# Differential attention: the weighted values computed with queries on the partitions, head norms by sums along the free axis, four transposes a head

**Trace summary.** One profiled execution on the slowest core, in us unless ns is written; L12 is line 12 of the kernel. 1 busy time (PEld: TensorE's weight loads), 2 busy tenths in 40 slices (PEclk: granted clock), 3 DMA queues, 4 the chain that ended last, 5 costly groups with the idle time before them and its releaser, 6 DMA issues.

```text
span 4066.2 us, 52151 instructions
## 1 busy us (share of the span) xinstructions
PE 3758.4 (92%) x19667; PEld 3124.5 (77%) x19667; DVE 1823.3 (45%) x2051; ACT 1221.3 (30%) x1849; POOL 1490.7 (37%) x619
## 2 busy tenths in 40 slices
PE   8888899999998999989998989998999877889998
PEld 8776799999975788868886768886888655567886
DVE  2552235446354554442336542335234599634224
ACT  3532232223134222232223432223222322533222
POOL 3221134444320344434444044444444423034444
PEclk9998899999997899999999999999999988999999
DMA  3110022222210122212222012222222211022222
GB/s 145 59 63 31 32 73 83 89 89 93 75 51 1 62 94 98 93 68 97 94 98 78 27 68 95 96 97 74 94 97 98 73 52 62 1 83 72 94 93 83
DMA packets 85400, 307.72 MB, mean 76 GB/s; under 512 B 9456, under 2 KB 9712, under 8 KB 85104
## 3 DMA queue, kind: packets, MB, share of 16 engines
q1 hardware_dynamic: 84816, 304.28, 21.5%
q10 hardware_dynamic: 416, 1.05, 0.1%
HBM read 303.19 MB, written 2.10 MB: 75 GB/s over the span
## 4 chain that ended last, share of the span: by engine, by line
issue 43%; PE 39%; POOL 15%; DVE 2%; POOLq 0%; DVEq 0%; ACT 0%; ACTq 0%
PE psum L308 36%; POOL w_lo L279 13%; POOL resid L703 2%; DVE square_sum L486 1%; PE psum L1652 1%; PE psum L1616 0%; DVE arena L926 0%; PE psum L523 0%; PE psum L1636 0%; PE psum L516 0%; DVE y_lo L914 0%; POOLq L278 0%; DVE arena L924 0%; DVEq L925 0%; POOLq L235 0%
## 5 line engine op out<-in xcount | busy, mean ns | idle before, releaser
L279 POOL TENSOR_TENSOR w_lo<-w_raw,w_hi 128x1024 fp32r<-128x1024 f32 x567 | 1421.8, 2508 | 2516.6 <-ACT w_hi L272 2516.6
L272 ACT ACTIVATE w_hi<-w_raw 128x1024 fp32r<-128x1024 f32 x567 | 600.4, 1059 | 2106.4 <-PE psum L308 2082.7
L308 PE MATMUL psum<-x_hi,w_hi 128*128 128x512 f32 (+1 forms) x2936 | 991.8, 364 | 75.2 <-POOL w_lo L279 73.7
L308 PE MATMUL psum<-x_lo,w_hi 128*128 128x512 f32 (+1 forms) x2936 | 987.6, 363 | 0.0
L308 PE MATMUL psum<-x_hi,w_lo 128*128 128x512 f32 (+1 forms) x2936 | 982.7, 361 | 0.0
L308 PE MATMUL psum<-y_hi,w_hi 128*128 128x264 f32 (+1 forms) x2528 | 735.3, 336 | 41.1 <-DVE arena L1064 18.8
L308 PE MATMUL psum<-y_lo,w_hi 128*128 128x264 f32 (+1 forms) x2528 | 736.1, 337 | 0.0
L308 PE MATMUL psum<-y_hi,w_lo 128*128 128x264 f32 (+1 forms) x2528 | 733.2, 336 | 0.0
L308 PEld LDWEIGHTS psum<-x_hi,w_hi 128*128 128x128 f32 x2936 | 528.7, 190 | 182.1 <-POOL w_lo L279 88.0
L308 PEld LDWEIGHTS psum<-x_lo,w_hi 128*128 128x128 f32 x2936 | 526.4, 190 | 88.3 <-issue 1.4
L308 PEld LDWEIGHTS psum<-x_hi,w_lo 128*128 128x128 f32 x2936 | 527.3, 191 | 86.5
(11 more groups left out here) (384 smaller groups left out, 3091.7 us busy)
## 6 DMA issues: line engine op xcount, KB each, us to landing
w_raw<-in_weights SPq DMA_DIRECT2D x567, 512.0 KB, 3.2
resid<-in_xT SPq DMA_DIRECT2D x8, 264.0 KB, 7.5
out_dram<-resid SPq DMA_DIRECT2D x8, 256.0 KB, 2.0
arena<-in_lru_w SPq DMA_DIRECT2D x1, 1024.0 KB, 9.9
rope_sb<-in_rope SPq DMA_DIRECT2D x1, 528.0 KB, 11.4
mats<-in_mats SPq DMA_DIRECT2D x1, 512.0 KB, 10.1
rope_sb<-in_rope ACTq DMA_DIRECT2D x1, 512.0 KB, 3.7
arena<-in_pool_inv ACTq DMA_DIRECT2D x1, 512.0 KB, 4.4
```

The source lines that it names most:

```text
L272: nc.scalar.activation(WH[:, (n + c) % 2, :], RAW[:, (n + c) % 4, :], ACT.Copy).then_inc(high_ready, 1)
L279: nc.gpsimd.tensor_tensor(WL[:, (n + c) % 2, :], RAW[:, (n + c) % 4, :], WH[:, (n + c) % 2, :], ALU.subtract).then_inc(low_ready, 1)
L308: last = mm(o[:, a, :], wt[:, ws, k * P:k * P + P], x[:, k, a * (w // banks):(a + 1) * (w // banks)], start=(k == 0 and p == 0), stop=(k = ...
```

**Old kernel.**

| what | before |
|---|---|
| median of 3 runs | 4063.26 us |
| profiled execution: own time / span | 4067.98 us / 4066.2 us |
| busy share of the span: PE, PEld (weight loads), DVE, ACT, POOL (GpSimd) | 92%, 77%, 45%, 30%, 37% |
| mean granted TensorE clock | 0.951 |
| first scores of differential attention start | 1180.53 us |
| last copy of values from PSUM starts | 1295.80 us |
| sums over partitions (64 short matmuls) | 13.81 us from 1297.21 us |

**Reference program.**

```python
def _diff_attend(qb, q_pos, kh, vh, k_pos, lam):
    """qb: (B,H,2,Lq,d), kh: (B,H,2,Lk,d), vh: (B,H,Lk,dv)."""
    s = jnp.einsum('bhcqd,bhckd->bhcqk', qb, kh)
    mask = k_pos[None, :] <= q_pos[:, None]
    p = jax.nn.softmax(jnp.where(mask, s, -jnp.inf), axis=-1)
    pd = p[:, :, 0] - lam * p[:, :, 1]
    return jnp.einsum('bhqk,bhkv->bhqv', pd, vh)

def _diff_attn(hn, w_in, lam_vecs, subln, w_out, lambda_init):
...
    o = jnp.concatenate([o_meta, o_rest], axis=2)
    o = o * lax.rsqrt(jnp.mean(o * o, axis=-1, keepdims=True) + EPS) * subln.astype(f32)
    o = o * (1.0 - lambda_init)
    o = o.transpose(0, 2, 1, 3).reshape(bsz, t_all, C_HEADS * C_V_DIM).astype(hn.dtype)
    return o @ w_out
```

**Modification.** The values are now multiplied unit by unit (`values`), right behind the transposes of the next unit, with the transposed map as the stationary operand: queries come out on the partitions and the head's 128 channels along the free axis. ACT then takes the squares of a head with a running sum along the free axis, inside the unit loop; there are no sums over partitions and no matmuls that spread the reciprocals any more. After the loop each head is scaled by its reciprocals (half by ACT, half by DVE), transposed back by four PE transposes into one PSUM bank, and split from PSUM into high (ACT) and low (DVE) with the norm's gain. For the fourth unit of each head the transpose of the meta keys waits until ACT has copied the other transposes out of the bank. The product with `c_out` waits for the last low part before it starts; before, its first tile took each part as it came.

```diff
--- before.py
+++ after.py
@@ -193,7 +193,7 @@
             "ml_gate", "ml_abs", "ml_m", "ml_em", "ml_tr", "ml_col", "ml_vt", "ml_vc", "ml_bc", "ml_bcc",
             "ml_s", "ml_dg", "ml_d", "ml_p", "ml_pv", "ml_h", "ml_sig", "ml_rc", "ml_og",
             "c_lam", "c_lex", "c_mask", "c_rot", "c_rope", "c_vt", "c_vc", "c_s", "c_mx", "c_e", "c_pd", "c_pt",
-            "c_ptc", "c_pv", "c_o",
+            "c_ptc", "c_pv", "c_o", "c_ss", "c_dev", "c_sq", "c_root", "c_onl", "c_onh", "c_ot",
             "e_pool", "e_pm", "e_dup", "e_kd", "e_rot", "e_rope", "e_vt", "e_vc", "e_mask", "e_s", "e_mx", "e_e", "e_sk",
             "e_pt", "e_ptc", "e_ptd", "e_pv", "e_o", "e_ot", "inv_loaded",
             "o_dt", "o_ab", "o_tr", "o_cv", "o_si", "o_xt", "o_xc", "o_cb", "o_cc", "o_xs", "o_of", "o_oe", "o_bc",
@@ -439,7 +439,7 @@
             READY_AT[name] = ready
             at += size
 
-            if not (name.startswith(("mlp0_", "mlp1_", "ffn")) or name in ("e_attn", "o_g")):
+            if not (name.startswith(("mlp0_", "mlp1_", "ffn")) or name in ("ch", "e_attn", "o_g")):
                 ready += size
 
         def split_end(name):
@@ -1281,6 +1281,11 @@
         QT = T2 // P
         C_UNITS = [(h, i) for h in range(C_HEADS) for i in range(QT)]
         T_BANK, O_BANK = 6, 7
+        C_SS, C_DEV, C_ROOT = (COL[:, 32 * i:32 * i + 32] for i in range(3))
+
+        def transposed(n):
+
+            return n + 1 + (n + 1) // QT
 
         def score_pairs(n):
 
@@ -1379,42 +1384,56 @@
                     last = mm(G[:, bank, t0 - k0:t0 - k0 + P], ident_b[:, :], mask_b[:, :], start=False, stop=True)
                 last.then_inc(st["c_s"], 1)
 
-            def head_values(h):
-
-                pe.wait_ge(st["c_ptc"], QT * (h + 1))
-                mm(G[:, O_BANK, :], VT_META[0:META, P * h:P * h + P], PT_META[:, :], start=True, stop=False)
-                for b in range(QT):
-                    last = mm(G[:, O_BANK, P * b:T2], VT[:, b, P * h:P * h + P], PT[:, b, P * b:T2],
-                              start=False, stop=(b == QT - 1))
-                last.then_inc(st["c_pv"], 1)
+            def values(n):
+
+                h, i = C_UNITS[n]
+                pe.wait_ge(st["c_ptc"], transposed(n))
+                if i == 0 and h:
+
+                    pe.wait_ge(st["c_o"], h)
+                out = G[:, O_BANK, P * i:P * i + P]
+                mm(out, PT_META[:, P * i:P * i + P], VT_META[0:META, P * h:P * h + P], start=True, stop=False)
+                for b in range(i + 1):
+                    last = mm(out, PT[:, b, P * i:P * i + P], VT[:, b, P * h:P * h + P], start=False, stop=(b == i))
+                if i == QT - 1:
+                    last.then_inc(st["c_pv"], 1)
 
             scores(0)
             scores(1)
             for n, (h, i) in enumerate(C_UNITS):
                 if n + 2 < len(C_UNITS):
                     scores(n + 2)
-                if i == 0 and h:
-                    head_values(h - 1)
                 pe.wait_ge(st["c_pd"], n + 1)
                 if n:
 
-                    pe.wait_ge(st["c_ptc"], n)
+                    pe.wait_ge(st["c_ptc"], transposed(n - 1))
                 e = E0[n % 2]
                 for b in range(i + 1):
                     k0 = META + P * b
-                    nc.tensor.transpose(G[:, T_BANK, P * b:P * b + P], e[:, k0:k0 + P], ident[:, :])
+                    last = nc.tensor.transpose(G[:, T_BANK, P * b:P * b + P], e[:, k0:k0 + P], ident[:, :])
                 if i < 3:
-                    to = G[0:META, T_BANK, 384:512]
-                else:
-                    to = G[0:META, O_BANK, 0:P]
-                    if h:
-
-                        pe.wait_ge(st["c_o"], h)
-                nc.tensor.transpose(to, e[:, 0:META], ident[:, :]).then_inc(st["c_pt"], 1)
-            head_values(C_HEADS - 1)
-            heads_pe(pe, C_HEADS, 1, 8, A_HEADS, T2)
+                    last = nc.tensor.transpose(G[0:META, T_BANK, 384:512], e[:, 0:META], ident[:, :])
+                last.then_inc(st["c_pt"], 1)
+                if n:
+                    values(n - 1)
+                if i == 3:
+
+                    pe.wait_ge(st["c_ptc"], transposed(n) - 1)
+                    nc.tensor.transpose(G[0:META, T_BANK, 384:512], e[:, 0:META], ident[:, :]).then_inc(st["c_pt"], 1)
+            values(len(C_UNITS) - 1)
+
+            for h in range(C_HEADS):
+                pe.wait_ge(st["c_onl"], h + 1)
+                pe.wait_ge(st["c_onh"], h + 1)
+                if h >= 4:
+
+                    pe.wait_ge(h_low, SPLIT_AT["ch"][0] + h - 3)
+                for i in range(QT):
+                    last = nc.tensor.transpose(G[:, h % 4, P * i:P * i + P], QA[:, h, P * i:P * i + P], ident[:, :])
+                last.then_inc(st["c_ot"], 1)
             pe.wait_ge(psum_free, CHUNKS["c_out"] + 4)
-            product(pe, CHUNKS["c_out"], 8, YH, YL, parts=SPLIT_AT["ch"][0])
+            pe.wait_ge(h_low, split_end("ch"))
+            product(pe, CHUNKS["c_out"], 8, YH, YL, follow=True)
 
         def diff_act(act):
             first_act(act, "mix1", CHUNKS["cq"])
@@ -1440,20 +1459,49 @@
                                                 bias=NEGM[n % 2][:, c:c + 1], accum_out=total)
                 last.then_inc(st["c_e"], 1)
 
+            def squares(h):
+
+                act.drain()
+                act.wait_ge(st["c_o"], h + 1)
+                for i in range(QT):
+                    last = nc.scalar.activation(RS[:, P * i:P * i + P], QA[:, h, P * i:P * i + P], ACT.Square,
+                                                accum_out=C_SS[:, QT * h + i:QT * h + i + 1])
+                last.then_inc(st["c_ss"], 1)
+
             exponents(0)
             for n, (h, i) in enumerate(C_UNITS):
                 if n + 1 < len(C_UNITS):
                     exponents(n + 1)
-                if i == 0 and h:
+                if h and i < 3:
 
                     act.wait_ge(st["c_pv"], h)
-                act.wait_ge(st["c_pt"], n + 1)
-                nc.scalar.activation(PT[:, 0:i + 1, P * i:P * i + P],
-                                     G[:, T_BANK, 0:P * i + P].rearrange("p (j m) -> p j m", m=P), ACT.Copy)
-                src = G[0:META, T_BANK, 384:512] if i < 3 else G[0:META, O_BANK, 0:P]
-                nc.scalar.activation(PT_META[:, P * i:P * i + P], src, ACT.Copy).then_inc(st["c_ptc"], 1)
-            act.wait_ge(st["c_o"], C_HEADS)
-            heads_act(act, "ch", QA, C_HEADS, 1, 8, A_HEADS, YH, T2)
+                act.wait_ge(st["c_pt"], transposed(n) - (i == 3))
+                last = nc.scalar.activation(PT[:, 0:i + 1, P * i:P * i + P],
+                                            G[:, T_BANK, 0:P * i + P].rearrange("p (j m) -> p j m", m=P), ACT.Copy)
+                if i == 3:
+                    last.then_inc(st["c_ptc"], 1)
+                    act.wait_ge(st["c_pt"], transposed(n))
+                nc.scalar.activation(PT_META[:, P * i:P * i + P], G[0:META, T_BANK, 384:512],
+                                     ACT.Copy).then_inc(st["c_ptc"], 1)
+                if i == 2 and h:
+                    squares(h - 1)
+            squares(C_HEADS - 1)
+            act.wait_ge(st["c_dev"], 1)
+            nc.scalar.activation(C_DEV, C_DEV, ACT.Sqrt).then_inc(st["c_sq"], 1)
+            act.wait_ge(st["c_root"], 1)
+
+            def scaled(h):
+                for i in range(2):
+                    last = nc.scalar.activation(QA[:, h, P * i:P * i + P], QA[:, h, P * i:P * i + P], ACT.Copy,
+                                                scale=C_ROOT[:, QT * h + i:QT * h + i + 1])
+                last.then_inc(st["c_onl"], 1)
+
+            scaled(0)
+            for h in range(C_HEADS):
+                if h + 1 < C_HEADS:
+                    scaled(h + 1)
+                act.wait_ge(st["c_ot"], h + 1)
+                nc.scalar.activation(YH[:, h, 0:T2], G[:, h % 4, :], ACT.Copy, scale=GAIN_C).then_inc(h_high, 1)
             tail_act(act, CHUNKS["c_out"], "mlp1", resid(True), T2, True)
 
         def diff_dve(dve):
@@ -1522,7 +1570,24 @@
             dve.drain()
             ts(SUM0, SUM0, EPS, None, ALU.mult)
             dve.drain()
-            heads_dve(dve, "ch", QA, C_HEADS, 1, C_V, [GAIN_C] * C_HEADS, 8, A_HEADS, YH, YL, T2, floor=SUM0)
+            dve.wait_ge(st["c_ss"], C_HEADS)
+            stt(C_DEV, C_SS, 1.0 / C_V, SUM0, ALU.mult, ALU.add).then_inc(st["c_dev"], 1)
+            dve.wait_ge(st["c_sq"], 1)
+            nc.vector.reciprocal(C_ROOT, C_DEV)
+            dve.drain()
+            dve.sem_inc(st["c_root"], 1)
+
+            def scaled(h):
+                o = QA[:, h, 2 * P:4 * P].rearrange("p (j m) -> p j m", m=P)
+                r = C_ROOT[:, QT * h + 2:QT * h + 4].rearrange("p (j m) -> p j m", m=1)
+                tt(o, o, r.broadcast_to([P, 2, P]), ALU.mult).then_inc(st["c_onh"], 1)
+
+            scaled(0)
+            for h in range(C_HEADS):
+                if h + 1 < C_HEADS:
+                    scaled(h + 1)
```

(2 more changed lines are left out.)

**After the run.** The kernel needs nearly the same time, 0.39% less.

The changed kernel takes 4049.98 us (median of 6 runs, 4044.12 to 4054.03) against 4064.26 us before (6 runs): ratio 0.9961, 95% interval 0.9949 to 0.9973, so 14.3 us are gone, small but clear of the noise. The profiled execution took 4049.67 us, its span is 4047.9 us, and the mean granted clock is 0.953.

The account below looks back on a forecast made before the run. The stretch from first scores to output product was taken as a chain across PE, ACT and DVE, so savings pass to the end: tail 24 plus loop 20 make 44 us, so 4019 us; predicted 4020 us, range 4004 to 4038.

Parts of the forecast that it names:

- The tail: From the last head's value matmuls to the output product: 41.0 us become about 17 us, saving 24 us.
- the loop: Loop over the heads: 40 us of DVE idle time go, 20 us come back through added work, leaving 20 us of gain.
- 40 of DVE's 47.1 idle us ahead of the copies can go: In the loop, ahead of eight value copies: value work moves behind the next unit's transposes, so 40 us of idle go.
- PE's value work hardly changes: In the loop: PE's value matmuls keep nearly their cost and only move behind the next unit's transposes; no separate size given.
- a nearly full PE: In the loop: with squares and the split meta transpose, a nearly full PE was to give 20 us back.
- Squares on ACT give back 8 x 1.5 us: In the loop: squares on ACT cost 8 x 1.5 us, part of the 20 us given back.
- The split transpose of the meta keys: In the loop: splitting the meta transpose costs 8 x 0.5 us, part of the 20 us given back.
- The clock: In the loop: TensorE stays at 0.5, eight heads take 149 instead of 115 us, kernel about 4073 us; slower: chance 0.04.

**Why the prediction was wrong: the tail came as forecast, the loop did not.**

The main cause of the measured gain is the tail. From the last copy of values to the output product it went from 41.0 to 18.1 us, a saving of 22.9 us; the forecast had 24. The loop over the 32 units gave 6.6 us of it back (115.3 to 121.9), where the forecast had 20 us of gain. That is most of the miss, 26.6 of 30 us: 4020 us with a range of 4004 to 4038 were forecast, 4049.98 us were measured. The main cause of the loop's miss is that the copy of a head's values still waited for the head's last value matmul, with TensorE at half clock for more of the loop: with the copy one unit later, and ACT's wait for that matmul taken away, the kernel took 4028.22 us.

**The tail: right.** The forecast replaced sums over partitions and spreading matmuls by a chain of copy, squares, table load, root, and a pipe over eight heads, for about 17 us; 18.1 us were measured, the same in every kernel with the new tail.

**"40 of DVE's 47.1 idle us ahead of the copies can go": this step failed.** The step held that values multiplied behind the next unit's transposes would no longer keep DVE waiting. After the change 40.0 us of idle time stand there still. Cutting the values in four moved three quarters of the calls forward, but a copy takes a whole head, and the head's last values come on PE behind the next head's first transposes; DVE's queue stands still until then, and ACT is held by the same matmul. With the copy one unit later and ACT's wait for that matmul taken away, the idle time ahead of the copies fell to 6.9 us and the loop to 99.3 us. So the place of the copy, with ACT's wait, decides whether the idle time goes, and not the cutting of the values. What the waits were worth is less than their length: a head at full clock fell from 12.16 to 11.10 us, 8.5 us in eight heads, and the other 14 us of the loop went with the clock (0.90 instead of 0.77). PE was then busy for 10.37 us of a head. Against the 11.96 us of before, even PE without a single wait would save 1.6 us a head, 13 us in all, so at full clock 40 us were never there to be won: PE's own work stood behind most of the idle time.

**"PE's value work hardly changes": wrong.** Multiplied in the old place, fourteen matmuls of 128 columns a head took PE 4.57 us at full clock, and the five wide ones 3.31 us. That is 1.26 us a head, 10 us in eight; the forecast had left about 4 us for a nearly full PE.

**"Squares on ACT give back 8 x 1.5 us": too large.** With the old value matmuls and the squares in the loop, a head at full clock took 12.48 instead of 11.96 us: 0.52 us a head, 4.2 us in all. The split transpose of the meta keys (0.5 us a head in the forecast) wasn't measured by itself.

Put together at full clock, a head goes from 11.96 us by +0.52 (squares) and +1.26 (form) to 13.74. That is a sum: with fourteen narrow matmuls in the old place no head ran wholly at full clock, and one took 14.33 us at a clock of 0.88. The new place with its split transpose brings it down to the measured 12.16, that is about 1.6 us by difference, where 5 us had been forecast. So at full clock the loop as a whole gained nothing: +0.2 us a head.

**The clock: named as the strongest way to a slower kernel, in part what happened.** Eight heads of 12.16 us are 97 us, but the loop took 121.9. With PE's waits ahead of the second and third unit's transposes filled by 16 small matmuls a head and all else the same, the loop took 99.6 us, its mean clock rose from 0.77 to 0.98, and the kernel went from 4049.98 to 4029.88 us. So the stretches at half clock (1.2 GHz) behind these waits cost the changed kernel some 20 us, shown by that run. The loop before had them too, at a mean clock of 0.81: eight heads of 11.96 us are 96 us, and it took 115.3. The change left such waits in place and spent a little more of the loop at half clock; of the 6.6 us that the loop lost, 1.6 are eight heads' 0.20 us at full clock, and the other 5 go with the clock (0.77 for 0.81). The forecast took its idle time and its durations from a loop that was partly at half clock, as if the two were apart.

The Trainium skill's page "TensorE: Matmul & The Clock Gate", section "HAM oscillation — how this bites in real kernels", tells of a kernel whose loop sends TensorE back to the lower clock in every iteration by waiting for data between bursts of matmuls. By that rule, the trace agrees in part, with waits for DVE in place of DMA: 0.77 with the waits, 0.98 with them filled. It differs in two points, and there the measurement decides: on the page each wait is longer than the burst of matmuls before it, and here the two waits of a full-clock head are 1.57 us of 12.16; and the clock did not fall in every head.

What stays open: the same waits stand in every head, and the clock didn't fall in each; in the changed kernel two heads in a row, from 1232.47 to 1256.79 us, went without a fall, with waits of 1.31 and 0.26 us in the second. Nor does more waiting by itself mean a lower clock: with the meta tokens' part of the values left out PE was busy for only 8.32 us of a head of 11.42, and the loop's clock was 0.91. Why the clock falls behind one wait and not behind another isn't shown. Each kernel's clock is read from one profiled execution. That the loop with the old value matmuls ran at 0.91 with the squares and at 0.81 before the change, without them, isn't explained; the times of the runs (4038.06 us against 4064.57) agree with the shorter loop and the shorter tail together.

**What to carry to other kernels.**

Before counting idle time ahead of a wait as a gain, look for the last piece that the wait needs and add up the work of the engine that is waited for: while the waiting instruction stands right behind that last piece, moving the other pieces forward leaves the wait where it is. When a stage shows a granted clock between 0.5 and 1, price it twice, per iteration at full clock and by the share at half clock, and see what TensorE waited for ahead of each fall; here filling two short waits a head with small matmuls into a bank about to be overwritten gained 20 us, and moving one copy a unit later with one wait taken out gained 22 us, each more than the whole change (14.3 us). When the orientation of a matmul is turned, count its matmuls and time one call, since the same products in narrower pieces are not free (3.31 to 4.57 us).

**What the runs showed of the hardware that was not expected.**

Single waits of TensorE of at most 1.31 us stood ahead of all five falls of the clock inside the changed loop: 1.31 us ahead of a head's second transposes, and in four of the five also 0.26 or 0.93 us ahead of its third. Behind them the clock was at half for stretches of up to some 13 us (1220 to 1233 us), in which TensorE was busy all the time. The same waits also stood in a head in which the clock stayed at 1.00 (1244.63 to 1256.79 us). And 128 added bf16 matmuls in those waits made the kernel 20 us shorter without moving a full-clock head by 0.01 us.
